# A reordered prologue: five slots for the conditioning blocks, waits per PSUM bank, and the first norm beside the last filter unit

**Trace summary.** How to read it: one execution, slowest core, us unless ns; L and a number is a source line. 1 busy time by engine, 2 the same in 40 slices (tenths; PEclk the granted TensorE clock), 3 DMA queues, 4 the chain that set the end, 5 groups by cost and what they waited for, 6 DMA issues and landing times.

```text
span 2089.9 us, 25261 instructions
## 1 busy us (share of the span) xinstructions
PE 2010.5 (96%) x9690; PEld 1599.3 (77%) x9690; DVE 1217.6 (58%) x1641; ACT 647.3 (31%) x655; POOL 85.8 (4%) x157
## 2 busy tenths in 40 slices
PE   7799999999999999999999999999999997899999
PEld 3368888886875676888888688888877776499998
DVE  3467767558556757677665776423363345765445
ACT  3341222224222214222222422122234345434343
POOL 0001001000000000101000011000000002000000
PEclk9699999999999999999999999999999998999999
DMA  8225555441221012555544155322312223034553
GB/s 303 101 101 191 195 179 198 162 141 61 101 90 52 0 65 89 198 186 194 186 171 151 61 201 201 120 100 92 119 62 95 76 79 113 21 126 157 183 182 118
DMA packets 48321, 272.56 MB, mean 130 GB/s; under 512 B 5380, under 2 KB 6020, under 8 KB 24840
## 3 DMA queue, kind: packets, MB, share of 16 engines
q1 hardware_dynamic: 28536, 195.22, 26.2%
q0 software_dynamic: 19728, 76.55, 10.8%
HBM read 270.70 MB, written 1.05 MB: 130 GB/s over the span
## 4 chain that ended last, share of the span: by engine, by line
PE 89%; DVE 7%; ACT 2%; DMA 1%; issue 1%; POOL 0%; DVEq 0%; ACTq 0%; SPq 0%
PE ps L1279 25%; PE ps L1280 25%; PE ps L1281 25%; PE ps L1547 3%; PE ps L1557 2%; PE ps L1272 2%; DVE tn L810 1%; PE ps L1637 1%; DVE act_lo L796 1%; PE ps L1473 1%; PE ps L1716 1%; DVE w_lo L722 1%; PE ps L1458 1%; ACT w_hi L384 1%; PE ps L1600 1%
## 5 line engine op out<-in xcount | busy, mean ns | idle before, releaser
L1279 PE MATMUL ps<-act_hi,w_hi 128*128 128x512 f32 (+1 forms) x2728 | 987.2, 362 | 21.5 <-DVE w_lo L722 12.7
L1280 PE MATMUL ps<-act_lo,w_hi 128*128 128x512 f32 (+1 forms) x2728 | 981.5, 360 | 0.0
L1281 PE MATMUL ps<-act_hi,w_lo 128*128 128x512 f32 (+1 forms) x2728 | 981.1, 360 | 0.0
L722 DVE TENSOR_TENSOR w_lo<-w_raw,w_hi 128x2048 fp32r<-128x2048 f32 x172 | 394.0, 2291 | 491.7 <-ACT w_hi L384 491.7
L1279 PEld LDWEIGHTS ps<-act_hi,w_hi 128*128 128x128 f32 x2728 | 517.5, 190 | 110.7 <-DVE w_lo L722 15.0
L1281 PEld LDWEIGHTS ps<-act_hi,w_lo 128*128 128x128 f32 x2728 | 517.7, 190 | 76.3
L1280 PEld LDWEIGHTS ps<-act_lo,w_hi 128*128 128x128 f32 x2728 | 517.8, 190 | 74.9 <-issue 0.2
L384 ACT ACTIVATE w_hi<-w_raw 128x2048 fp32r<-128x2048 f32 x172 | 329.1, 1913 | 626.4 <-PE ps L1281 626.4
L744 DVE SCALAR_TENSOR_TENSOR ada_w<-ada_w,cond_bc 128x1024 f32<-128x1024 f32 x128 | 156.1, 1219 | 0.0
L744 DVE SCALAR_TENSOR_TENSOR ada_prod<-ada_w,cond_bc 128x1024 f32<-128x1024 f32 x128 | 156.0, 1219 | 0.0
L427 ACT ACTIVATE silu_g<-ps 128x1024 f32<-128x1024 f32 (+1 forms) x44 | 40.5, 920 | 307.3 <-PE ps L1281 307.3
(11 more groups left out here) (199 smaller groups left out, 1095.8 us busy)
## 6 DMA issues: line engine op xcount, KB each, us to landing
w_raw<-w_stream_dram SPq DMA_DIRECT2D x172, 1024.0 KB, 4.8
ada_w<-ada_rows_dram POOLq DMA_DIRECT2D x128, 512.0 KB, 3.7
ada_raw<-ada_stream_dram POOLq DMA_DIRECT2D x8, 1024.0 KB, 9.0
bd<-bd_dram SPq DMA_DIRECT2D x4, 768.0 KB, 6.3
edecay<-log_decay_dram SPq DMA_DIRECT2D x4, 512.0 KB, 17.5
h<-tokens_dram SPq DMA_DIRECT2D x1, 2048.0 KB, 16.7
wg<-wg_dram SPq DMA_DIRECT2D x3, 512.0 KB, 5.4
w3aug<-w3aug_dram SPq DMA_DIRECT2D x4, 260.0 KB
```

The source lines that it names most:

```text
L722: dve.tensor_tensor(w_lo[:, g % 2, :], w_raw[:, g % 2, :], w_hi[:, g % 2, :].bitcast(F32), ALU.subtract).then_inc(w_lo_done, 1)
L1279: pe.matmul(out, wh, xh, start=start, stop=False)
L1280: pe.matmul(out, wh, xl, start=False, stop=False)
L1281: return pe.matmul(out, wl, xh, start=False, stop=stop)
```

**Starting point.**

- median of 3 runs: 2089.85 us
- profiled execution: own time / its span: 2091.54 us / 2089.9 us
- TensorE busy: 2010.5 us (96%)
- VectorE busy: 1217.6 us (58%)
- ScalarE busy: 647.3 us (31%)
- granted clock, mean: 0.98
- chain that ended last: PE 89%, DVE 7%, ACT 2%, DMA 1%, issue 1%

**Computes.**

```python
h_lat = x + pos_embed_2d(n_lat, x.shape[-1], x.dtype)[None]
m_lat = [m[:, None, :] for m in ada_chunks(c, ada_w[l], ada_b[l])]      # silu(c) @ w + b
h_lat = h_lat + 0.5 * m_lat[2] * swiglu(ada_pre(h_lat, norm_g[l, 0], m_lat[0], m_lat[1]), ...)
...
h = jnp.sin(f_freq[0] * (feats @ f_w1 + f_b1))          # hyena_filters
h = jnp.sin(f_freq[1] * (h @ f_w2 + f_b2))
h = (h @ f_w3 + f_b3).reshape(n, HY_ORDER, 2, d)
h = h * exp(-t_norm * exp(log_decay))                   # window
k = concat([fwd, 0, bwd]); k = k * rsqrt(sum(k * k) + 1e-12)
k_freq = jnp.fft.rfft(k, axis=1)
```

**Modification.** The conditioning blocks get five slots, and their loads start behind the first two constants. The filter tables get two slots instead of four, the first weight block is loaded ahead of the last table. ScalarE makes the first window ahead of the second sine; spectra are emptied bank by bank; the tokens are squared two tiles at a time during units 1 and 2; the root, the diagonal and the rows of the first norm stand inside unit 3, ahead of its second spectrum part. Two runs of filler products (keep_warm) go. The semaphore counts are renumbered, and the taps are signalled bank pair by bank pair.

```diff
-        w3aug = over("w3aug", [P, 4, 2, 512], scr_at)
-        edecay = over("edecay", [P, 4, 2, 512], scr_at + 16384)
+        w3aug = over("w3aug", [P, 2, 2, 512], scr_at)
+        edecay = over("edecay", [P, 2, 2, 512], scr_at + 8192)
+        fsd = over("fsd", [P, 2, 2, 512], scr_at + 16384)
+        dft_f = over("dft_f", [P, 2, 2, 256], scr_at + 24576)
         pos = over("pos", [P, KT, LAT], scr_at + 32768)
         window = over("window", [P, 2, 2, 512], w_lo_at + 4 * BLK)
-        dft_f = over("dft_f", [P, 2, 2, 256], act_at)
+        fmlp = over("fmlp", [P, 4, 256], act_at)
         fk = over("fk", [P, 2, 2, 512], act_at + 4096)
-        fsd = over("fsd", [P, 2, 2, 512], act_at + 12288)
-        fsq = over("fsq", [P, 2, 2, 512], act_at + 20480)
-        fmlp = over("fmlp", [P, 4, 256], act_at + 28672)
+        hsq = over("hsq", [P, 3, 2, TOK], act_at + 12288)
+        fsq = over("fsq", [P, 2, 2, 512], act_at + 24576)
         fsmall = over("fsmall", [P, 384], tmp_at)
+
+        ada_in = [ada_raw[:, 0], ada_raw[:, 1], over("ada_in2", [P, 4, 512], w_hi_at + 4 * BLK)[:],
+                  over("ada_in3", [P, 4, 512], kst_at + 16384)[:], over("ada_in4", [P, 4, 512], kst_at + 24576)[:]]
...
             def filter_unit(u):
-                sp.dma_start(w3aug[0:FILT + 1, u], dram["w3aug"][u]).then_inc(s_w3[u], 16)
-                sp.dma_start(edecay[:, u].rearrange("p d c -> p (d c)"),
+                if u >= 2:
+                    sp.wait_ge(f_pe, PE_F[f"taps{u - 2}_1"])
+                    sp.wait_ge(f_act, ACT_F[f"window{u - 2}"])
+                sp.dma_start(w3aug[0:FILT + 1, u % 2], dram["w3aug"][u]).then_inc(s_w3[u], 16)
+                sp.dma_start(edecay[:, u % 2].rearrange("p d c -> p (d c)"),
                              dram["log_decay"][u].to_broadcast([P, 1024])).then_inc(s_decay[u], 16)
 
             filter_unit(0)
@@ -297,8 +311,8 @@
             sp.dma_start(h[:], dram["tokens"]).then_inc(s_tok, 16)
             sp.dma_start(pos[:], dram["pos"]).then_inc(s_pos, 16)
             filter_unit(2)
+            load_w(0)
...
             filter_unit(3)
-            load_w(0)
             load_w(1)
...
-            for s in range(2):
-                pool.dma_start(ada_raw[:, s], dram["ada_stream"][s]).then_inc(ada_loaded[s], 16)
-            for q in range(1, ADA_PAIRS):
-                for s in range(2):
-                    pool.wait_ge(ada_used, 2 * q - 1 + s)
-                    pool.dma_start(ada_raw[:, s], dram["ada_stream"][2 * q + s]).then_inc(ada_loaded[s], 16)
+            pool.wait_ge(s_mlp, 32)
+            for j in range(2 * ADA_PAIRS):
+                if j >= 5:
+                    pool.wait_ge(ada_used, j - 4)
+                pool.dma_start(ada_in[j % 5], dram["ada_stream"][j]).then_inc(ada_loaded[j % 5], 16)
...
-            for stage in range(2):
+            def sine(stage):
...
+            def tap_squares(u):
+
                 act.wait_ge(f_dve, DVE_F[f"taps{u}"])
                 if u > 0:
                     act.wait_ge(f_pe, PE_F[f"sums{u - 1}"])
                 act.activation(fsq[:], fk[:], ACT.Square).then_inc(f_act, 1)
-                if u < 3:
-                    windows(u + 1)
-                if u == 3:
-                    squares(0, ALLC, range(4, KT))
-                act.wait_ge(f_pe, PE_F[f"re{u}"])
-                act.activation(kst[:, o, 0:2, c * 512:c * 512 + 512], ps[:, 6:8, :], ACT.Copy).then_inc(f_act, 1)
-                if u == 3:
-                    root(0, ALLC)
-                act.wait_ge(f_pe, PE_F[f"im{u}"])
-                act.activation(kst[:, o, 2:4, c * 512:c * 512 + 512], ps[:, 6:8, :], ACT.Copy).then_inc(f_act, 1)
-                if u == 2:
-                    squares(0, ALLC, range(0, 4))
-                    split_w(0)
-            act.wait_ge(f_pe, PE_F["sums3"])
-            act.activation(rnorm[:].rearrange("p o c -> p (o c)"), ps[:, 5, 16:32], ACT.Sqrt,
-                           bias=col("eps_filt")).then_inc(f_act, 1)
+
+            def token_squares(b):
+
+                act.wait_ge(h_ready, 2 * b + 2)
+                if b == 3:
+                    act.wait_ge(f_dve, DVE_F["hadd0"])
+                act.activation(hsq[:, (0, 1, 2, 1)[b]], h[:, 2 * b:2 * b + 2, :], ACT.Square).then_inc(f_act, 1)
+
+            def spectrum_out(u, part):
+
+                for m in range(2):
+                    act.wait_ge(f_pe, PE_F[f"{('re', 'im')[part]}{u}_{m}"])
+                    act.activation(kst[:, u // 2, 2 * part + m, u % 2 * 512:u % 2 * 512 + 512], ps[:, 6 + m, :],
+                                   ACT.Copy).then_inc(f_act, 1)
+
+            sine(0)
+            windows(0)
+            sine(1)
+            tap_squares(0)
+            windows(1)
+            spectrum_out(0, 0)
+            spectrum_out(0, 1)
+            token_squares(0)
+            token_squares(1)
+            windows(2)
+            tap_squares(1)
+            spectrum_out(1, 0)
+            spectrum_out(1, 1)
+            windows(3)
+            act.activation(col("warm"), col("one"), ACT.Sqrt)
+            token_squares(2)
+            token_squares(3)
+            tap_squares(2)
+            spectrum_out(2, 0)
+            split_w(0)
+            spectrum_out(2, 1)
+            root(0, ALLC)
+            tap_squares(3)
+            spectrum_out(3, 0)
...
             affine(0, ALLC)
             split_w(1)
+            spectrum_out(3, 1)
+            act.wait_ge(f_pe, PE_F["sums3"])
+            act.activation(rnorm[:].rearrange("p o c -> p (o c)"), ps[:, 5, 16:32], ACT.Sqrt,
+                           bias=col("eps_filt")).then_inc(f_act, 1)
...
+                    if n == 0 and k == 4:
+                        dve.wait_ge(f_pe, PE_F["sums3"])
...
+            def add_token_squares(b):
+
+                dve.wait_ge(f_act, ACT_F[f"hsq{b}"])
+                if b > 1:
+                    dve.wait_ge(f_dve, DVE_F[f"hadd{b - 2}"])
+                dve.tensor_tensor(hsq[:, 0], hsq[:, 0], hsq[:, (0, 1, 2, 1)[b]], ALU.add).then_inc(f_dve, 1)
+
+            taps(0)
+            sum_diff(0)
+            ada_copy(0)
+            ada_bias(0)
+            add_taps(0)
+
+            taps(1)
+            dve.wait_ge(s_tok, 16)
+            dve.wait_ge(s_pos, 16)
+            for m in range(KT):
+                dve.tensor_tensor(h[:, m, LATC], h[:, m, LATC], pos[:, m, :], ALU.add).then_inc(h_ready, 1)
+            sum_diff(1)
+            ada_copy(1)
+            add_token_squares(1)
+            ada_bias(1)
+            add_taps(1)
+
+            taps(2)
+            sum_diff(2)
+            ada_copy(2)
+            add_token_squares(2)
+            add_token_squares(3)
+            dve.wait_ge(f_dve, DVE_F["hadd2"])
+            dve.tensor_tensor(sq_sum[:], hsq[:, 0, 0], hsq[:, 0, 1], ALU.add).then_inc(f_dve, 1)
+            ada_bias(2)
+            add_taps(2)
+
+            taps(3)
+            split_w(0)
+            sum_diff(3)
+            ada_copy(3)
+            rms_diag(0, ALLC)
+            ada_bias(3)
             scales(0)
-            for m in range(4, KT):
-                add_squares(0, m, ALLC)
-
-            norm(0, ALLC)
+            add_taps(3)
+            scaled(0, ALLC)
             split_w(1)
...
-                    pe.wait_ge(ada_mods, ADA_PAIRS)
+                    pe.wait_ge(f_act, ACT_F["std"])
...
             def spectrum(u, part):
 
                 pe.wait_ge(f_dve, DVE_F[("sum", "diff")[part] + str(u)])
-                if part == 1:
-                    pe.wait_ge(f_act, ACT_F[f"re{u}"])
-                elif u > 0:
-                    pe.wait_ge(f_act, ACT_F[f"im{u - 1}"])
-                else:
-                    pe.wait_ge(s_fdft, 16)
                 for m in range(2):
+                    if part == 1:
+                        pe.wait_ge(f_act, ACT_F[f"re{u}_{m}"])
+                    elif u > 0:
+                        pe.wait_ge(f_act, ACT_F[f"im{u - 1}_{m}"])
+                    elif m == 0:
+                        pe.wait_ge(s_fdft, 16)
                     for t in range(2):
                         mm = pe.matmul(ps[:, 6 + m, :], dft_f[:, part, t, m * P:m * P + P],
                                        fsd[:, part, t], start=t == 0, stop=t == 1)
-                mm.then_inc(f_pe, 1)
+                    mm.then_inc(f_pe, 1)
...
             keep_warm(7, 8)
             taps(0)
             ada_pair(0)
-            keep_warm(7, 3)
-            for u in range(4):
-                if u < 3:
-                    taps(u + 1)
-                if u == 0:
-                    ada_turn(0)
+            taps(1)
+            ada_turn(0)
+            for u in range(2):
                 spectrum(u, 0)
-                if u < 3:
-                    ada_pair(u + 1)
-                else:
-                    square_sums(0, ALLC)
                 spectrum(u, 1)
-                if u < 3:
-                    ada_turn(u + 1)
                 sums(u)
+                ada_pair(u + 1)
+                taps(u + 2)
```

(126 more changed lines are left out.)

**Forecast.** The prologue was taken as a chain through TensorE, VectorE, ScalarE and conditioning loads, the rest as TensorE-bound. 62 us of work from 16.65 us gives 79 us, plus 9 us of gaps near 88 us: 2060 us, 8 in 10 between 2050 and 2073.

**Effect.** Run time went down by 1.3%.

The changed kernel takes 2065.18 us (median of 4 runs, 2056.53 to 2065.93) against 2090.39 us of the kernel before (median of 4): a ratio of 0.9866, 95% interval 0.9851 to 0.9881. The profiled execution took 2065.93 us, its span is 2064.2 us.

A forecast was written before the change was run, and what follows sets the result against it.

The forecast's parts named there:

- Without gaps the feed-forward would start at 79 us: Prologue: with TensorE at full clock and never waiting, the first feed-forward product starts at 79 us, 38 us earlier.
- The sum, 62 us of work from 16.65 us on: TensorE's prologue work at full clock: four units of 14.9 us and about 2 us for the first norm.
- I leave 9 us for handovers, one late load and a stretch at the lower clock: start near 88 us: Prologue: 9 us allowed for gaps; first feed-forward product near 88 us, 29 to 30 us saved, so 2060 us.
- Five slots start the second pair's load before the first is used, so that wait should go: Prologue's conditioning loads: the 15.59 us that the chain of waits gives to one pair of blocks should go.
- No wait over about 3 us, if tokens and positions arrive by 32 us: Prologue: ScalarE and VectorE followed through the new order show no wait over about 3 us, given those arrivals.
- Everything behind it is bound by TensorE and should keep its length: Everything behind the prologue, from the first feed-forward product at 117.46 us on: TensorE-bound, length unchanged.

**Why the prediction was right about the prologue, and where its steps missed.**

**The cause of the gain.** The kernel became 25 us faster because TensorE waits far less for the other engines and the loads between the pieces of the prologue: the first feed-forward product comes 29.8 us earlier (117.46 to 87.68 us). Neither the clock nor the slots explain it. With small filler products in the waits of the old order, so that the clock is kept in most of them, that product starts at 108.50 us, only 9.0 us earlier; the new order with such products ahead of unit 2's taps, at the full clock throughout, has it at 79.92 us, 28.6 us apart. In the old order the filler and the waits come to 6.2 us around the second conditioning pair, 2.8 and 4.1 us ahead of the taps of units 2 and 3 (VectorE), 11.2 us ahead of the last unit's spectra (token squares and weight split on VectorE and ScalarE ahead of its taps), three times 0.93 us ahead of the sums of squares and 3.4 us of the kernel's own filler, together about 30; in the new order 4.9 us of filler and a wait of 0.4 us are left. This accounts for about 25 of the 28.6 us. Of the single parts, each was small: five slots given alone to the kernel before, the product came 1.7 us later; with only two slots in the new order it starts at 85.4 us, no later than with five; without the waits per bank TensorE waits three times 1.27 us; with the norm back at the end the last part of the prologue is about 4 us longer. What remains, the order of taps, conditioning pairs, spectra and token squares, has no run of its own: it follows from what is left over and from the rows, and is not shown apart.

**"Without gaps the feed-forward would start at 79 us."** The sum, 62 us of work from 16.65 us on, was about 4 us too large. The changed kernel with filler products ahead of unit 2's taps ran at the full clock throughout and takes 63.4 us from its first taps (16.50 us) to the first feed-forward product, but 4.7 us of that are filler and 0.4 us a wait: the work is about 58 us. The lengths of rows overlap a little (taps of 3.70 us are followed after 3.63), and the sum added the lengths. That this kernel starts at 79.92 us is chance, as the filler makes up for the error.

**"I leave 9 us for handovers, one late load and a stretch at the lower clock: start near 88 us."** The start came at 87.68 us, but by luck: the gaps took nearly 13 us, and the two errors of 4 us cancel. The kinds of gap were named rightly. The late table cost a wait of 5.2 us, the rows at the lower clock behind it 5.9 us (7.17, 1.71 and 8.77 us instead of 3.70, 0.95 and 7.11), a conditioning block 1.1 us and a wait for VectorE 0.4 us. The granted clock is 0.54 from 40 to 50 us, nearly all of it at the 1.2 GHz level, after TensorE had waited 5.2 us; it is 1.00 there in the profiles of three kernels with the same order of the work whose table landed in time. By the Trainium skill, "TensorE: Matmul & The Clock Gate", section "HAM oscillation — how this bites in real kernels", a wait for a transfer between groups of matmuls lets the clock be throttled, and the next group starts at the half rate. The trace agrees: the group behind the wait took 7.17 us instead of 3.70.

**"Five slots start the second pair's load before the first is used, so that wait should go."** The wait went, but as a reason for the gain this step failed. The 15.59 us that the chain of waits showed are the time of a load from issue to landing, and TensorE stood idle for only 1.03 and 3.83 us of it:

```profile
33.27 1.06 PE L1319 MATMUL ps<-ada_raw,cond_pad 128*32 128x512 f32 x8 [1.03 <-DMA ada_raw<-ada_stream_dram]
38.16 1.93 PE L1319 MATMUL ps<-ada_raw,cond_pad 128*32 128x512 f32 x8 [3.83 <-DMA ada_raw<-ada_stream_dram]
```

Given alone to the kernel before, five slots removed that wait and left the median as it was (2092.65 us, ratio 0.9995, 0.9979 to 1.0011; four of its ten executions were 6 us or more faster than the others, none of them profiled): the positions then took 35.1 us to land instead of 19.0, and TensorE waited 4.09 us for a filter table instead. In the new order two slots are as good as five (2062.11 us against 2065.18 us, ratios to before 0.9857 and 0.9866 with overlapping intervals). A chain of waits says what ended last; it does not say how long the engine stood idle for it, that nothing else ends just behind it, nor whose bandwidth the cure takes. By the Trainium skill, "DMA: Bandwidth & Descriptors", section "Issuing engines are not separate DMA queues", transfers begun by different engines run on the same 16 DMA engines and interleave. The trace agrees: the share of DMA is 1.01 to 1.03 in each 10 us stretch from 20 to 50 us of the kernel before with five slots, where SyncE's load of the positions became slow as GpSimd issued more at the start. In the new order it took 20.2 us with two slots and 22.6 to 32.8 us in four kernels with five.

**"No wait over about 3 us, if tokens and positions arrive by 32 us."** The condition failed: the positions landed near 39.9 us and the table of unit 2 was waited for until 42.6 us, 5.2 us. In three kernels with the same head they landed at 28, 30 and 34 us, and that wait was not there. The condition was not checked against the bytes that the new slots put ahead.

**"Everything behind it is bound by TensorE and should keep its length."** Missed by 4 us. The stage with the score-times-value products of the mLSTM took 44.5 us instead of 40.7, at a granted clock of 0.83 in a stretch that had 1.00. All six profiled kernels whose prologue was 9 us or more shorter show 44.4 to 44.6 us there; the two with the old start (117.5 and 119.1 us) show 40.7. So 3.7 us came back in each kernel whose later work moved forward by this much, with edits as different as filler in the old order and the new order itself; why the clock falls there at one timing and not at the other is open, and moving that stage alone was not tried.

**The total.** 2060 us was forecast, 2065.18 us measured: the prologue's gain as forecast (29.8 us), less the 4 us given back. One run of four took 2056.5 us. In the profiled executions the positions, issued at the same point of kernels with the same head, landed 22.6, 24.2, 27.6 and 32.8 us after issue, and only the last of these, the changed kernel's, had the lower clock between 40 and 60 us. The shortest run of the four, with a mean granted clock of 0.987 against 0.984 in the others, fits a table that came in time, but it has no profile.

**What to carry to other kernels.**

Before a wait at the top of the chain is bought off with more buffers, sum the bytes that then go ahead of every other early load: where the DMA engines are full, the wait only moves to another tensor. Reorder first, so that the engine with the most work has something to do while each load and each helper engine's step runs. Where waits are left that another engine sets, small filler products can keep the clock: in the old order the taps behind them took 3.7 instead of 7.20 us, and the prologue became 9.0 us shorter, though the total did not change clearly (ratio 0.9991, 0.9978 to 1.0003). In front of a load that comes at different times, look at when it landed before a filler is given the credit: the one ahead of unit 2's taps met no wait in its profile and pushed the taps back by 4.7 us. Judge a shortened prologue by its own end too, not only by the total.

**What the runs showed that was not expected.**

- The same loads, issued at the same point of kernels with the same head (positions at 5.5 to 7.0 us), landed up to 10 us apart (22.6 to 32.8 us after issue). A single profile of a stage bound by loads can mislead: with the norm moved late the profiled prologue ended 5 us earlier than in the changed kernel.
- A wait of 1.90 us between products (37.12 us, two slots) was followed by taps at the lower clock (7.20 us), and two waits of 1.38 and 2.06 us by a granted clock of 0.66 in the first feed-forward products (norm moved late); single waits of 1.27 us (waits per bank undone) and of 1.70 us (norm moved late) were not. Fillers did not hold it throughout in the old order (0.83 from 40 to 50 us, 0.69 from 80 to 90 us).
- The same untouched mLSTM stage took 40.7 or 44.4 to 44.6 us, depending on when it started.
